# The seventh expert slot used once, then home of the embedding projection, with its products behind the fifth expert group

### What is the reference?

```python
x = x + hier_moe(rmsnorm(x, g_ffn[i]), w_router_grp[i], w_router_exp[i],
                 w_exp_gate[i], w_exp_up[i], w_exp_down[i])
ple_gate = jax.nn.sigmoid(rmsnorm(x, g_ple[i]) @ w_ple_gate[i])
x = x + (p[i] @ w_ple_proj[i]) * ple_gate
...
return rmsnorm(x, g_final)
```

### What does the change do?

Slot 7 (`aux`) holds expert 6 only, and then the embedding's input and weights (`w_ple_proj`). Experts from 7 on go round the six other slots. The load of `w_ple_proj` is issued after the down weights of experts 14 to 17. `ple_proj` runs behind `down(4)` in place of behind `down(6)`. The gate weights `w_pg0` and `w_pg1` go into the slots of experts 26 and 27.

```diff
+        RING = NSLOT - 1
+        def home(e):
+            return e_slot[e if e < NSLOT else (e - NSLOT) % RING]
+        def quad_ahead(e):
+            return (e - NSLOT if e < NSLOT + RING else e - RING) // 4
+        late = e_slot[NSLOT - 1]
+        pT_ple, w_ple = late[:, 0:512], late[:, 512:2560].rearrange("p (c n) -> p c n", c=2)
+        f_sil, f_act, sq_junk = late[:, 0:512], late[:, 512:1024], late[:, 1024:2048]
+        plev = late[:, 2560:4608].rearrange("p (q d) -> p q d", q=QT)
+        gf = late[:, 4608:5632]
+        pg_home = (home(EXPERTS - 6), home(EXPERTS - 5))
+        x3T = pg_home[0][:, 4096:6144].rearrange("p (c t) -> p c t", c=KD)
+        tail_gth = [pg_home[1][:, 4096:4608], pg_home[1][:, 4608:5120]]
+        w_ple_gate = [v[:, 0:4096].rearrange("p (c n) -> p c n", c=KD) for v in pg_home]
...
+        PLE_QUAD = 4
...
             def load_gate_up(e):
-                slot, quad = e_slot[e % NSLOT], e // 4
+                quad = e // 4
                 if e >= NSLOT:
-                    sp.wait_ge(gu_done, (e - NSLOT) // 4 + 1)
-                sp.dma_start(slot[:, 0:4096], w_exp[e, :, 0:4096]).then_inc(ld_gu[quad % 2], 16)
+                    sp.wait_ge(gu_done, quad_ahead(e) + 1)
+                sp.dma_start(home(e)[:, 0:4096], w_exp[e, :, 0:4096]).then_inc(ld_gu[quad % 2], 16)
...
-            for first in range(NSLOT, EXPERTS - 8, 4):
-                for e in range(first, first + 4):
+            for group in ((7, 8, 9, 10), (11, 12, 13), (14, 15, 16, 17), (18, 19, 20, 21), (22, 23, 24, 25), (26, 27)):
+                for e in group:
                     load_gate_up(e)
-                for e in range(first, first + 4):
+                for e in group:
                     load_down(e)
-            load_gate_up(27)
-            load_down(27)
-            for e in (28, 29, 30):
+                if group[0] == 14:
+                    sp.wait_ge(down_done, 2)
+                    sp.dma_start(late[:, 0:2560], a["w_ple_proj"]).then_inc(ld_ple, 16)
+            for e in (28, 29, 30, 31):
                 load_gate_up(e)
-            sp.wait_ge(gu_done, QUADS - 1)
-            sp.dma_start(aux[:, 0:2560], a["w_ple_proj"]).then_inc(ld_ple, 16)
-            load_gate_up(31)
             for e in (28, 29, 30, 31):
                 load_down(e)
-            for k, to in enumerate((mid, arena)):
-                sp.dma_start(to[:, 0:4096], a[f"w_pg{k}"]).then_inc(ld_pg[k], 16)
+            for k in range(2):
+                sp.dma_start(pg_home[k][:, 0:4096], a[f"w_pg{k}"]).then_inc(ld_pg[k], 16)
...
                 down(k)
-            pe.wait_ge(ld_ple, 16)
-            pe.wait_ge(m_Gc, 2 * QUADS)
-            ple_proj(0)
-            pe.wait_ge(acc_done, 2 * (QUADS - 2))
-            pe.wait_ge(m_STc, QUADS - 1)
-            ple_proj(1)
+                if k == PLE_QUAD:
+                    pe.wait_ge(ld_ple, 16)
+                    pe.wait_ge(m_Gc, 2 * (k + 2))
+                    ple_proj(0)
+                    pe.wait_ge(acc_done, 2 * k)
+                    pe.wait_ge(m_STc, k + 1)
+                    ple_proj(1)
             scatter_matrix_last()
             pe.wait_ge(over_ready, 1)
             n_over = pe.value_load(over[0:1, 15:16], min_val=0, max_val=MAX_OVER)
             gate_up(QUADS - 1)
-            pe.wait_ge(ple_pc, 2)
             scatter_open(0)
```

More of the change, by code:

```diff
@@ L280, in hybrid_layer @@
         ys_last = work[:, SLOT_E:SLOT_E + 1024]
[L281 to L286, removed]
         ld_cmp, ld_first, ld_cst, ld_bias = sem("ld_cmp"), sem("ld_first"), sem("ld_cst"), sem("ld_bias")
@@ L416, in hybrid_layer @@
         NSLOT = len(e_slot)
-        w_ple_gate = [v[:, 0:4096].rearrange("p (c n) -> p c n", c=KD) for v in (mid, arena)]
+        RING = NSLOT - 1
[12 more added lines that the diff above has]
+        w_ple_gate = [v[:, 0:4096].rearrange("p (c n) -> p c n", c=KD) for v in pg_home]
         w_out1 = arena[:, 0:4096].rearrange("p (c n) -> p c n", c=KD)
@@ L487, in load_gate_up @@
             def load_gate_up(e):
-                slot, quad = e_slot[e % NSLOT], e // 4
+                quad = e // 4
                 if e >= NSLOT:
-                    sp.wait_ge(gu_done, (e - NSLOT) // 4 + 1)
-                sp.dma_start(slot[:, 0:4096], w_exp[e, :, 0:4096]).then_inc(ld_gu[quad % 2], 16)
+                    sp.wait_ge(gu_done, quad_ahead(e) + 1)
+                sp.dma_start(home(e)[:, 0:4096], w_exp[e, :, 0:4096]).then_inc(ld_gu[quad % 2], 16)
             def load_down(e):
-                slot, quad = e_slot[e % NSLOT], e // 4
+                quad = e // 4
                 if e >= NSLOT:
-                    sp.wait_ge(down_done, (e - NSLOT) // 4 + 1)
-                sp.dma_start(slot[:, 4096:6144], w_exp[e, :, 4096:6144]).then_inc(ld_dn[quad % 2], 16)
+                    sp.wait_ge(down_done, quad_ahead(e) + 1)
+                sp.dma_start(home(e)[:, 4096:6144], w_exp[e, :, 4096:6144]).then_inc(ld_dn[quad % 2], 16)
             load_gate_up(0)
@@ L990, in gather @@
                 pe.wait_ge(m_S, k + 1)
+                if k == PLE_QUAD + 2:
+                    pe.wait_ge(ple_pc, 2)
                 for half in range(2):
@@ L1013, in gate_up @@
                 pe.wait_ge(ld_gu[k % 2], 64 * (k // 2 + 1))
-                w = [e_slot[(4 * k + i) % NSLOT][:, 0:4096].rearrange("p (b c n) -> p b c n", b=2, c=KD) for i in range(4)]
+                w = [home(4 * k + i)[:, 0:4096].rearrange("p (b c n) -> p b c n", b=2, c=KD) for i in range(4)]
                 for c in range(KD):
@@ L1033, in down @@
                 pe.wait_ge(ld_dn[k % 2], 64 * (k // 2 + 1))
-                w = [e_slot[(4 * k + i) % NSLOT][:, 4096:6144].rearrange("p (j n) -> p j n", j=2) for i in range(4)]
+                w = [home(4 * k + i)[:, 4096:6144].rearrange("p (j n) -> p j n", j=2) for i in range(4)]
                 for dh in range(2):
@@ L1069, in scatter_open @@
                     pe.wait_ge(m_STc, k + 1)
+                    pe.wait_ge(acc_done, 2 * k)
                 else:
-                    pe.wait_ge(ple_pc, 1)
+                    pe.wait_ge(m_Gc, 2 * QUADS)
                 for dh in range(2):
@@ L1422, in _ @@
                 if k == QUADS - 1:
-                    ple_copy(0)
-                    ple_copy(1)
                     act.wait_ge(over_ready, 1)
@@ L1431, in _ @@
                 outputs(k)
+                if k == PLE_QUAD:
+                    ple_copy(0)
+                    ple_copy(1)
             with act.If(n_over > 0):
```

### Where does the old version spend its time?

How to read it: one execution, slowest core, us unless ns; L and a number is a source line. 1 busy time by engine, 2 the same in 40 slices (tenths; PEclk the granted TensorE clock), 3 DMA queues, 4 the chain that set the end, 5 groups by cost and what they waited for, 6 DMA issues and landing times.

```text
span 704.5 us, 8323 instructions
## 1 busy us (share of the span) xinstructions
PE 632.4 (90%) x3520; PEld 425.6 (60%) x3520; DVE 229.3 (33%) x514; ACT 143.8 (20%) x361; POOL 13.1 (2%) x18
## 2 busy tenths in 40 slices
PE   5999999999999999999999999997558685679996
PEld 3588868855787788888888845644132241324344
DVE  2005345444296561654421013612021020211223
ACT  3014213222321206111200002211010110102144
POOL 1000000000101100100000000000000000000000
PEclk9999999999999999999999999999797898979999
DMA  8912363343330306205229585989999999999601
GB/s 353 407 47 109 120 220 139 120 181 120 120 113 8 120 0 267 92 14 239 106 77 415 225 342 224 429 345 423 432 423 427 430 422 431 424 426 423 276 0 60
DMA packets 15158, 168.22 MB, mean 239 GB/s; under 512 B 1680, under 2 KB 2192, under 8 KB 3216
## 3 DMA queue, kind: packets, MB, share of 16 engines
q1 hardware_dynamic: 15120, 167.67, 58.2%
HBM read 166.62 MB, written 1.05 MB: 238 GB/s over the span
## 4 chain that ended last, share of the span: by engine, by line
PE 80%; DMA 16%; DVE 2%; ACT 1%; issue 0%; SPq 0%; ACTq 0%
PE ps L559 77%; DMA s_wslot<-w_expert 6%; DMA s_segments<-w_expert 3%; DMA s_aux<-w_expert 3%; DMA s_mid<-w_expert 3%; DMA s_wslot<-w_gz 1%; PE ps L645 1%; DVE s_xn L1496 0%; ACT s_work L1233 0%; PE ps L580 0%; ACT L1461 0%; DVE s_x L1969 0%; ACT s_work L1388 0%; ACT s_kv_win L1418 0%; DVE s_work L1555 0%
## 5 line engine op out<-in xcount | busy, mean ns | idle before, releaser
L559 PE MATMUL ps<-s_aux,s_wslot 128*128 128x256 f32 (+1 forms) x1040 | 225.2, 380 | 0.6 <-ACT s_mid L1227 0.6
L559 PEld LDWEIGHTS ps<-s_aux,s_wslot 128*128 128x128 f32 (+1 forms) x1040 | 190.8, 188 | 29.6 <-issue 3.4
L559 PE MATMUL ps<-s_wslot,s_work 128*32 128x512 f32 (+1 forms) x304 | 64.1, 617 | 21.8 <-DMA s_segments<-w_expert 8.6
L559 PE MATMUL ps<-s_work 128*32 128x512 f32 (+9 forms) x264 | 65.0, 429 | 1.4 <-DVE s_work L1694 0.8
L559 PE MATMUL ps<-s_segments,s_work 128*32 128x512 f32 (+3 forms) x140 | 57.4, 547 | 7.9 <-DVE s_x L1969 7.9
L559 PE MATMUL ps<-s_wslot,s_aux 128*128 128x512 f32 (+1 forms) x192 | 55.8, 447 | 0.6 <-DMA s_wslot<-w_gz 0.6
L559 PEld LDWEIGHTS ps<-s_wslot,s_aux 128*128 128x128 f32 x192 | 29.8, 195 | 23.1 <-issue 21.9
L559 PE MATMUL ps<-s_mid,s_wslot 128*128 128x256 f32 x192 | 43.3, 380 | 0.0
L1963 DVE TENSOR_TENSOR s_kv_win<-s_kv_win,ps 128x256 f32<-128x256 f32 x8 | 3.4, 422 | 122.4 <-ACT s_kv_win L1414 122.4
L559 PEld LDWEIGHTS ps<-s_wslot,s_work 128*32 128x32 f32 x304 | 16.2, 120 | 44.1 <-issue 18.3
L559 PE MATMUL ps<-s_aux,s_work 128*32 128x512 f32 x64 | 35.6, 720 | 7.6 <-DMA s_wslot<-w_expert 7.6
(11 more groups left out here) (328 smaller groups left out, 693.8 us busy)
## 6 DMA issues: line engine op xcount, KB each, us to landing
s_wslot<-w_expert SPq DMA_DIRECT2D x15, 2048.0 KB, 20.6
s_wslot<-w_g SPq DMA_DIRECT2D x8, 2048.0 KB, 8.5
s_wslot<-w_expert SPq DMA_DIRECT2D x15, 1024.0 KB, 21.5
s_work<-w_expert SPq DMA_DIRECT2D x5, 2048.0 KB, 17.2
s_wslot<-w_b SPq DMA_DIRECT2D x4, 2048.0 KB, 8.4
s_segments<-w_expert SPq DMA_DIRECT2D x4, 2048.0 KB, 26.2
s_mid<-w_expert SPq DMA_DIRECT2D x4, 2048.0 KB, 23.5
s_aux<-w_expert SPq DMA_DIRECT2D x4, 2048.0 KB, 22.2
```

What stands on the lines that cost most here:

```text
L559: return pe.matmul(out, lhsT, rhs, start=start, stop=stop, skip_group_check=True)
```

### How fast was the old version?

| what | value |
|---|---|
| time, median of 3 (lowest to highest) | 706.45 us (705.76 to 707.48) |
| the profiled execution's own time | 706.32 us |
| its span | 704.5 us |
| TensorE matmul busy | 632.4 us, 90% of the span |
| VectorE, ScalarE busy | 229.3 us, 143.8 us |
| mean granted TensorE clock | 0.965 of full speed |
| DMA, whole span | 168.22 MB, mean 239 GB/s |
| DMA, 440 to 705 us | 94.66 MB, mean 357 GB/s |
| TensorE waits for loads of expert weights | 38.1 us, the longest 8.6 us |

### What happened to the run time?

Run time went down by 0.64%.

The changed kernel takes 701.86 us (701.32 to 701.91, four executions), the kernel before 706.11 us over four executions (the three of the table above and one more, 705.19 us): a ratio of 0.9936, 95% interval 0.9924 to 0.9948. That is 4.25 us less by the medians, and 4.4 us by the spans of the two profiled executions (704.5 and 700.1 us).

The account below looks back on a forecast made before the run. The prediction took the load stream to set the pace, and expert 31's load to bound the last gate_up after the move. 706.45 less 5.2 us gained gave 701.25 us; it predicted 701.3 us, range 699.9 to 703.6.

Parts of the forecast that it names:

- The loads set the pace until the seventh group: From 440 to about 665 us loads run at 415 to 435 GB/s; TensorE's own work returns only from the seventh group.
- a gap of 7.58 us is free to fill: Behind down(4), from 581.84 us, TensorE waits for a load; the projection's 7.13 us just fit, spill under 1 us harmless.
- expert 31's load becomes the bound: Ahead of the last gate_up: weights land at 643.9 us, so it starts about 644, not 649.2; 5.2 of 7.1 us gained.
- Without the products TensorE could start the last gate_up at 642.6 us: At the last gate_up: products could start at 642.6 us, but would start at about 644 because of expert 31's load.
- All behind the last gate_up shifts as a block: After the last gate_up: last down weights (653.8 us) and both w_pg loads still come before they are asked for.
- The bytes ahead of expert 31 are the same: In the load queue: both load orders put the same bytes before expert 31's gate and up weights.
- The prediction's sum: Whole kernel: 706.45 us less the 5.2 us gained at the last gate_up gives 701.25 us.
- Six slots might let the queue run dry: At four group hand-overs: dry by 2 us each, 8 us lost, 709 us; slower by over 0.3% given 0.04.
- the 7 us that the prediction estimated: At the tightest hand-over between groups: about 7 us of queued loads were estimated to remain with six slots.

### Why was the prediction right?

The prediction was 701.3 us in a range of 699.9 to 703.6; the kernel took 701.86. The main cause of the gain is that the projection's sixteen products, 7.13 us of TensorE, left the path between the seventh group's down products and the last gate_up, for a place where TensorE waited for loads anyway. With the products put back alone, and all the rest of the change kept, the kernel took 707.62 us, 5.8 us above the changed kernel.

- **The loads set the pace until the seventh group, so a gap of 7.58 us is free to fill.** Right. With the products left out altogether the kernel took 702.16 us, against 701.86 with them: in their new place they cost nothing. They left 0.61 us of idle time ahead of the sixth group's gate_up.
- **The whole 7.13 us is not gained, because expert 31's load becomes the bound; 5.2 us are.** Right in mechanism, and in size as far as the traces show. The load was put at 643.9 us; in the trace of the kernel before it lands there (issued at 629.00 us, 14.9 us to landing), in the changed kernel at 644.4, and gate_up(7) started at 644.44 us behind 1.08 us of waiting for it. Counted from the end of the second group's gate_up, the gain in the two traces is 5.2 us. That the bound is bytes was shown from both sides. With the 1,280 KB load of the projection weights left out the kernel took 698.44 us, and both of the last two gate_up started 3.1 us earlier; with the same 1,280 KB loaded once more just ahead of experts 30 and 31 only the last one moved, by 3.08 us, and the kernel took 707.16 us. 1.31 MB at the 425 GB/s of the trace are 3.1 us.
- **Without the products TensorE could start the last gate_up at 642.6 us.** The rows that the prediction names give 642.1 (649.2 less 7.13). Nothing hangs on it, since the load comes later than either.
- **All behind the last gate_up shifts as a block.** Nearly. The last down weights, put at 653.8 us, ended a wait of 0.72 us at 654.38 us, where 0.46 us of waiting for ScalarE's copy had been: 0.26 us lost.
- **The bytes ahead of expert 31 are the same.** Right for expert 31. For the seventh group they are not: the 1,280 KB of the projection now travel ahead of its gate and up weights, and 1,024 KB of down weights behind them. 0.26 MB more at 425 GB/s are 0.6 us, and its gate_up starts 0.44 us later. The prediction's sum had no term for this, and needed none: expert 31 stays the bound at the end.
- **Six slots might let the queue run dry, 8 us lost.** It did not happen: no slice of the stream fell under 414 GB/s behind the first refill. The margin was thinner than the 7 us that the prediction estimated. At the tightest hand-over of the changed kernel the load issued at 629.70 us landed 9.8 us later; with 4.9 us for its own 2,048 KB, about 4.9 us of loads were still queued. Reckoned in the same way, the kernel before had 6.7 us or more at every hand-over behind the first refill (least at 611.95 us, where a load of 1,024 KB landed 9.2 us after its issue). With the ring and the load order changed but the products in their old place the kernel took 707.62 us against 705.99. 0.7 us of that lie in the traces between the second group and the seventh; 0.6 us would be the bytes of the point above.

The time came out 0.56 us over the forecast, but that flatters the sum a little: the forecast started from 706.45 us, and with one execution more the median of the kernel before is 706.11. The gain by the medians is 4.25 us (by the interval of the ratio 3.7 to 5.4), 1 us short of 5.2. The sum had no place for a difference ahead of the experts, and the two traces show one of 0.78 us, of which the first load of weights makes 0.65 (10.11 us in the kernel before, 10.76 in the changed one). It is not the first load alone: over the five traces with the new ring that load took 10.04 to 10.84 us, yet the second group's gate_up ended 0.75 to 1.43 us later than before in all five. In the two where the load was short (products left out, projection load left out) the 166 matmuls from about 441 us on took 26.04 us and not 24.36, at a granted clock of 0.50 from 444 to 448 us against 0.57 to 0.65 in the others. Whether the change has a part in this late start or chance made it was not tried, and stays open. A kernel with the products moved and all seven slots kept was not tried either: the projection's weights would have no place by then.

The stream's 414 to 437 GB/s agree with the Trainium skill, "DMA: Bandwidth & Descriptors", section Bandwidth, which has 425 GB/s for a load of 16 MB into SBUF with one core alone.

### What carries over to other kernels?

Work that depends on nothing recent is worth moving from a stretch where its engine sets the end into a wait of that engine, and the trace tells beforehand what it brings: the smaller of the work's own time and the distance to the next bound, here the landing of the last big load (7.13 us of work, 5.2 us gained). Landing times in a full queue can be worked out back from a later load whose issue and landing the profile lists, by bytes over the measured rate: it gave 643.9 us for expert 31, and that is where the trace has it. Where the stream is the bound, as it is here, idle time in front of one matmul group is not what can be gained there: without 1,280 KB the kernel got 3.4 us faster while that idle time grew from 1.08 to 2.35 us.

### What did the runs show of the hardware?

**A wait for a load can cost twice, or nothing more than itself.** In front of the sixth group TensorE waited 7.58 us before the change, and the matmuls behind it ran at a granted clock of 0.50 to 0.56, the 1.2 GHz level at first; with the projection's products in that gap the clock stayed at 1.00, 2.4 GHz, and the gate_up took 7.12 us (9.60 us with the products left out). This made no difference to the time, because the next gate_up waits for a load. The extra 1,280 KB ahead of the last gate_up made a wait of 4.22 us there; the clock fell to 0.50 and cost 2.5 us more, all of it on the path, so a load worth 3.1 us cost 5.3. Behind the wait of 2.35 us in the kernel without the projection's load it stayed at 1.00. One such loss stood on the path of the kernel before: behind a wait of 6.84 us the seventh group's gate_up ran at 0.50 from 619 to 624 us, and its piece of the chain took 11.76 us, where the last group's piece with as many matmuls took 8.92. The changed kernel has the same loss (11.60 us), but there it ends ahead of the wait for expert 31's load. The Trainium skill, "TensorE: Matmul & The Clock Gate", section HAM oscillation, describes this: a DMA wait between bursts of matmuls lets the clock fall, so that the next burst starts at the lower one. The traces here agree for the waits of 4.22, 6.84 and 7.58 us; behind the one of 2.35 us the clock did not fall.

**Kernels that are alike in a part still differ there by a microsecond or two.** The first load landed 10.04 to 10.84 us after its issue in six traces, and the 164 matmuls behind it took 38.08 to 38.95 us; from there to 441 us the traces run alike, 1.6 us between the earliest and the latest. Then the 166 matmuls of the next stretch took 24.4 us in four of them and 26.04 in two; from 448 to 452 us the granted clock was 1.00 in the four and 0.82 and 0.89 in the two. A difference of half a microsecond between two traces is best counted from a point behind such stretches that the change can't reach.
